# A four-layer hybrid decoder trunk: each block of 1024 tokens run as two interleaved lanes of 512

**Trace summary.** How to read it: one execution, slowest core, us unless ns; L and a number is a source line. 1 busy time by engine, 2 the same in 40 slices (tenths; PEclk the granted TensorE clock), 3 DMA queues, 4 the chain that set the end, 5 groups by cost and what they waited for, 6 DMA issues and landing times.

```text
span 4696.2 us, 60170 instructions; the slowest of 8 cores (4651.2 to 4696.2 us)
## 1 busy us (share of the span) xinstructions
PE 3623.7 (77%) x18708; PEld 1651.3 (35%) x18708; DVE 1678.8 (36%) x3343; ACT 1250.9 (27%) x1947; POOL 830.3 (18%) x554
## 2 busy tenths in 40 slices
PE   5989667968879687986769856697687698586985
PEld 2434223423324233433324423343233244242442
DVE  2331445243352324323343044422334531434315
ACT  3231223121241223213432033311313420313203
POOL 2111202120131202021220120202102201102011
PEclk8779878989989898997889977898798799798997
DMA  3237323732026332644125422263210245232451
GB/s 71 38 61 74 48 32 63 73 50 45 1 45 78 51 62 40 77 52 111 33 37 72 47 49 41 46 72 50 39 34 26 45 55 65 37 51 41 59 57 48
DMA packets 426016, 243.71 MB, mean 52 GB/s; under 512 B 269930, under 2 KB 421002, under 8 KB 425658
## 3 DMA queue, kind: packets, MB, share of 16 engines
q0 software_dynamic: 402720, 206.58, 33.7%
q1 hardware_dynamic: 22986, 33.28, 2.2%
HBM read 436.97 MB, written 12.32 MB: 96 GB/s over the span
## 4 chain that ended last, share of the span: by engine, by line
PE 64%; DVE 11%; DMA 10%; ACT 7%; issue 5%; POOL 2%; DVEq 0%; SPq 0%; ACTq 0%; POOLq 0%
PE PS L314 63%; DMA ring<-mlp_w_down 3%; DMA ring<-mlp_w_up 3%; DVE xT L290 3%; DVE xTb L302 2%; DVE arena L290 2%; POOL xT L290 1%; ACT L287 1%; ACT zb L287 1%; ACT xTb L287 1%; ACT tmpf L287 1%; PE PS L317 1%; POOL arena L290 1%; DMA ring<-ple_w_proj 1%; ACT msq L287 1%
## 5 line engine op out<-in xcount | busy, mean ns | idle before, releaser
L314 PE MATMUL PS<-xTb,ring 128*128 128x512 bf16 (+1 forms) x8960 | 1810.2, 358 | 624.9 <-DVE xTb L302 392.7
L314 PEld LDWEIGHTS PS<-xTb,ring 128*128 128x128 bf16 x8960 | 780.9, 101 | 1606.2 <-issue 916.9
L314 PE MATMUL PS<-arena,ring 128*128 128x512 bf16 (+1 forms) x6480 | 1214.1, 346 | 161.8 <-DMA ring<-mlp_w_down 63.1
L314 PEld LDWEIGHTS PS<-arena,ring 128*128 128x128 bf16 x6480 | 549.9, 99 | 823.5 <-issue 258.7
L290 DVE TENSOR_TENSOR arena<-tmpf,PS 128x512 bf16<-128x512 f32 (+1 forms) x736 | 437.1, 597 | 906.3 <-ACT tmpf L287 582.1
L287 ACT ACTIVATE tmpf<-PS 128x512 f32<-128x512 f32 (+1 forms) x880 | 445.7, 513 | 1046.9 <-PE PS L314 1010.3
L294 DVE SCALAR_TENSOR_TENSOR xT<-xT,PS 128x512 f32<-128x512 f32 (+1 forms) x320 | 185.5, 582 | 1118.9 <-PE PS L314 1118.7
L287 ACT ACTIVATE zb<-xT 128x2048 bf16<-128x2048 f32 (+1 forms) x80 | 123.3, 1572 | 954.6 <-DVE xT L294 954.6
L287 ACT ACTIVATE xT<-xT,P 128x512 f32<-128x512 f32 (+1 forms) x320 | 206.2, 719 | 406.8 <-DVE xTb L302 406.7
L290 POOL TENSOR_TENSOR zsq<-xT 128x2048 bf16<-128x2048 f32 (+1 forms) x80 | 236.4, 2963 | 384.8 <-DVE xT L294 376.9
L314 PE MATMUL PS<-arena 128*128 128x512 bf16 x1088 | 243.4, 380 | 29.3 <-DVE arena L300 29.3
(11 more groups left out here) (102 smaller groups left out, 1725.2 us busy)
## 6 DMA issues: line engine op xcount, KB each, us to landing
ring<-mlp_w_up POOLq DMA_DIRECT2D x64, 1024.0 KB, 8.9
ring<-mlp_w_down POOLq DMA_DIRECT2D x64, 1024.0 KB, 10.6
ring<-ple_w_gate POOLq DMA_DIRECT2D x16, 1024.0 KB, 8.4
ring<-d_w_in POOLq DMA_DIRECT2D x12, 1024.0 KB, 9.2
ring<-a_w_in POOLq DMA_DIRECT2D x8, 1024.0 KB, 12.3
ostg<-xp SPq DMA_DIRECT2D x16, 512.0 KB, 4.1
pstg<-pp SPq DMA_DIRECT2D x64, 128.0 KB, 2.7
ring<-c_w_in POOLq DMA_DIRECT2D x8, 1024.0 KB, 9.0
```

The source lines that it names most:

```text
L314: pg.add("pe", lambda: nc.tensor.matmul(out, lhsT=lhsT, rhs=rhs, start=start, stop=stop), [lhsT, rhs], [out])
```

**Timings so far.**

- two timed executions: 4675.25 and 4872.52 us
- profiled execution: 4697.33 us
- its span on the slowest core (all: 4651.2 to 4696.2): 4696.2 us
- granted TensorE clock of that core, mean: 0.870
- TensorE matmuls, busy: 3623.7 us (77%)
- VectorE, ScalarE, GpSimd, busy: 36%, 27%, 18%
- queue of the weight loads: moved, share of 16 DMA engines: 206.58 MB, 33.7%
- loads of mlp_w_up, mlp_w_down, each 1024 KB: 64 and 64
- their median time from issue to landing: 8.9 and 10.6 us

**Task.**

```python
for i in range(DEPTH):                     # DEPTH = 4, D_MODEL = 1024, D_FF = 4096
    ...                                    # mix = mixer i: chunked gMLP, causal pooling,
    ...                                    # conformer convolution, short convolution
    x = layer_norm(DEEPNORM_ALPHA * x + mix, prm['ln1_g'][i], prm['ln1_b'][i])
    hid = jnp.square(jax.nn.relu(x @ prm['mlp_w_up'][i]))
    x = layer_norm(DEEPNORM_ALPHA * x + hid @ prm['mlp_w_down'][i], prm['ln2_g'][i], prm['ln2_b'][i])
    x = x + (p[i] @ prm['ple_w_proj'][i]) * jax.nn.sigmoid(x @ prm['ple_w_gate'][i])
```

**Modification.** Each block's program becomes a generator, `lane_body(blk, lane)`, over 512 tokens. Two of them are run in turn, each up to its next `yield`, which stands after every stage. The arena is split in half between the lanes, and the carried state (`hcar`, `gcar`, `qcar`) goes from lane to lane. A projection now sees one token tile per call, so that each weight tile is loaded once per lane; its window is one tile. The squares of the LayerNorm move from GpSimd to ScalarE, and the part of its normalisation that GpSimd did moves to VectorE. A write that follows a read or a write of the same engine now also gets a wait (TensorE apart). `advance()` is also called in the loops of the mixers.

```diff
             if (not dma) and (not po["dma"]) and po["issuer"] == issuer:
-                if issuer == "pe" or p not in raw:
+                if issuer == "pe":
                     continue
...
             act(zb[:, hh * 4:(hh + 1) * 4, 0:n], zv, AF.Copy)
-            tt(zsq[:, hh * 4:(hh + 1) * 4, 0:n], zv, zv, ALU.mult, eng="pool")
+            act(zsq[:, hh * 4:(hh + 1) * 4, 0:n], zv, AF.Square)
...
-        cp(nmrs[:, 0:n], PS[:, bm, 0:n])
         yield
-        NPOOL = 3 if n == 512 else 0
+        NPOOL = 0
...
         if win is None:
-            win = max(1, (NSLOT - 1) // len(specs))
+            win = 1
...
-    for blk in range(2):
-        has_s = blk == 1
+    LANE_B = ARENA_B // 2
...
+    def lane_body(blk, lane):
+        has_s = blk == 1 and lane == 1
+        first = blk == 0 and lane == 0
         tok0 = blk * NPB
-        NC = NPB + (NS if has_s else 0)
-        ctp = [(0, 512), (512, 512)]
+        co = lane * 512
+        WL = 512 + NS
+        ctp = [(co, 512)]
         ctiles = ctp + ([(NPB, NS)] if has_s else [])
+        abase = lane * LANE_B
+        jr = range(lane * 4, lane * 4 + 4)
...
             proj([(wv(w_up[l]), 0, 8, rhs_x)], 32, evac_hid, ctiles)
+            yield
             proj([(wv(w_down[l]), 0, 32, lambda k, c0, n: hid[:, k, c0:c0 + n])], 8, evac_z, ctiles, tile_chunks=1,
-                 after_ct=lambda c0, n: ln(xT, c0, n, "ln2_g", "ln2_b", l * 8, out_f=xT, out_b=xTb))
-
+                 after_ct=lambda c0, n, l=l: ln(xT, c0, n, "ln2_g", "ln2_b", l * 8, out_f=xT, out_b=xTb))
+            yield
...
+    for blk in range(2):
+        gens = [lane_body(blk, 0), lane_body(blk, 1)]
+        while gens:
+            for g_ in list(gens):
+                try:
+                    next(g_)
+                except StopIteration:
+                    gens.remove(g_)
+    flush()
     return finish()
```

More of the change, by code:

```diff
@@ L219, in build @@
     ring = sb("ring", [128, NSLOT, SLOT_ELEMS], BF16)
-    ARENA_B = 66944
+    ARENA_B = 67584
     arena = sb("arena", [128, ARENA_B // 4])
@@ L223, in build @@
     zb = sb("zb", [128, 8, 512], BF16); zsq = sb("zsq", [128, 8, 512], BF16)
-    msq = sb("msq", [128, 512]); rstd = sb("rstd", [128, 512]); nmrs = sb("nmrs", [128, 512]); var = msq; sd = msq
+    msq = sb("msq", [128, 512]); rstd = sb("rstd", [128, 512]); var = msq; sd = msq
     P = sb("P", [128, PV_ROWS])
@@ L496, in store_rows, with __init__, __getitem__, lview @@
         dma("sp", dst, st_[0:nrows, :])
-    for blk in range(2):
-        has_s = blk == 1
+    LANE_B = ARENA_B // 2
+    class LV:
+        def __init__(self, ap, co):
+            self.ap = ap
+            self.co = co
+        def __getitem__(self, key):
+            key = list(key)
+            sl = key[-1]
+            key[-1] = slice(sl.start - self.co, sl.stop - self.co)
+            return self.ap[tuple(key)]
+    def lane_body(blk, lane):
+        has_s = blk == 1 and lane == 1
+        first = blk == 0 and lane == 0
         tok0 = blk * NPB
-        NC = NPB + (NS if has_s else 0)
-        ctp = [(0, 512), (512, 512)]
+        co = lane * 512
+        WL = 512 + NS
+        ctp = [(co, 512)]
         ctiles = ctp + ([(NPB, NS)] if has_s else [])
+        abase = lane * LANE_B
+        jr = range(lane * 4, lane * 4 + 4)
+        def lview(off, shape, dt):
+            return LV(aview(abase + off, shape, dt), co)
         def load_tokens(src_rows_ap, nrows, col):
@@ L515, in load_tokens @@
                 cp(xTb[:, hh * 4:(hh + 1) * 4, col:col + nrows], xT[:, hh * 4:(hh + 1) * 4, col:col + nrows])
-        for j in range(8 if "load1" not in DBG else int([d for d in DBG if d.startswith('n=')][0][2:])):
+        for j in jr:
             load_tokens(xp[tok0 + j * 128: tok0 + (j + 1) * 128, :], 128, j * 128)
-        if "load1" in DBG or "loadall" in DBG:
-            return finish()
         if has_s:
             load_tokens(xs[:, :], NS, NPB)
+        yield
         for l in range(nlayers):
             kind = l % 4
-            for j in range(8):
+            for j in jr:
                 dma("sp", pstg[:, j, :], pp[l, tok0 + j * 128: tok0 + (j + 1) * 128, :])
@@ L529, in build, with ln1 @@
                 dma("sp", pstg[0:NS, 8, :], psm[l, :, :])
+            def ln1(c0, n, l=l):
+                ln(xT, c0, n, "ln1_g", "ln1_b", l * 8, out_f=xT, out_b=xTb)
             if kind == 0:
-                vT = aview(0, [8, NCM], F32)
-                vtm = aview(8 * NCM * 4, [8, 1024], BF16)
-                usT = aview(8 * NCM * 4 + 16384, [8, NCM], BF16)
+                vT = lview(0, [8, WL], F32)
+                vtm = aview(abase + 8 * WL * 4, [4, 1024], BF16)
+                usT = lview(8 * WL * 4 + 8192, [8, WL], BF16)
                 W = wv(a_w_in)
@@ L549, in build @@
                             tr(PS[:, bk, q * 128:(q + 1) * 128], vT[:, h, j * 128:(j + 1) * 128], ident[:])
-                        cp(vtm[:, j, hh * 512:(hh + 1) * 512], PS[:, bk, :])
+                        cp(vtm[:, j - lane * 4, hh * 512:(hh + 1) * 512], PS[:, bk, :])
                         if last:
@@ L563, in evac_u @@
                         for jj in range(4):
-                            j = c0 // 128 + jj
+                            jl = (c0 - co) // 128 + jj
                             o = PS[:, bk, jj * 128:(jj + 1) * 128]
@@ L567, in evac_u @@
                             mm(o, ones1[0:1, :], bslo[0:1, m * 128:(m + 1) * 128], False, False)
-                            mm(o, vtm[:, j, m * 128:(m + 1) * 128], wsT[:, m, :], False, True)
+                            mm(o, vtm[:, jl, m * 128:(m + 1) * 128], wsT[:, m, :], False, True)
                         tt(usT[:, m, c0:c0 + n], ut[:, 0:n], PS[:, bk, 0:n], ALU.mult)
@@ L574, in build @@
                 proj([(W, 0, 8, rhs_x)], 8, evac_u, ctiles)
-                proj([(wv(a_w_out), 0, 8, lambda k, c0, n: usT[:, k, c0:c0 + n])], 8, evac_z, ctiles,
-                     after_ct=lambda c0, n: ln(xT, c0, n, "ln1_g", "ln1_b", l * 8, out_f=xT, out_b=xTb))
+                yield
+                proj([(wv(a_w_out), 0, 8, lambda k, c0, n: usT[:, k, c0:c0 + n])], 8, evac_z, ctiles, after_ct=ln1)
+                yield
             elif kind == 1:
[L579 to L587, removed]
+                HLl = 15 + 512
+                hext = lview(0, [8, 15 + WL], F32)
+                mixT = lview(0, [8, WL], BF16)
+                o1 = 8 * (15 + WL) * 4
+                tA = aview(abase + o1, [HLl], F32)
+                tB = aview(abase + o1 + HLl * 4, [HLl], F32)
+                o2 = o1 + 2 * HLl * 4
+                poolT = lview(o2, [8, WL], BF16)
                 hs = smallf
-                if blk == 0:
-                    memset(hext[:, :, 0:15], 0.0)
-                else:
-                    cp(hext[:, :, 0:15], hcar[:, :, :])
+                if first:
+                    memset(hext[:, :, co:co + 15], 0.0)
+                else:
+                    cp(hext[:, :, co:co + 15], hcar[:, :, :])
+                if has_s:
+                    spt = [ostgn(), ostgn()]
                     for rt in range(2):
-                        dma("sp", spt[0:120, rt, :], spool[rt * 120:(rt + 1) * 120, :])
+                        dma("sp", spt[rt][0:120, :], spool[rt * 120:(rt + 1) * 120, :])
                 def evac_h(m, c0, n, ps_):
@@ L601, in build @@
                 proj([(wv(b_w_in), 0, 8, rhs_x)], 8, evac_h, ctiles)
-                if blk == 0:
-                    cp(hcar[:, :, :], hext[:, :, HL - 15:HL])
+                cp(hcar[:, :, :], hext[:, :, co + HLl - 15:co + HLl])
+                yield
                 for m in range(8):
@@ L606, in build @@
                     w = 2 << g
-                    cur = hext[:, m, 0:HL]
+                    cur = hext[:, m, co:co + HLl]
                     bufs = [tA, tB]
@@ L613, in build @@
                         dst = bufs[step % 2]
-                        tt(dst[:, lo:HL], cur[:, lo:HL], cur[:, lo - sh:HL - sh], ALU.add)
+                        tt(dst[:, lo:HLl], cur[:, lo:HLl], cur[:, lo - sh:HLl - sh], ALU.add)
                         cur = dst
@@ L618, in build @@
                         step += 1
-                    stt(poolT[:, m, 0:NPB], cur[:, 15:HL], 1.0 / w, hext[:, m, 15:HL], ALU.mult, ALU.subtract)
-                    if blk == 0:
+                    stt(poolT[:, m, co:co + 512], cur[:, 15:HLl], 1.0 / w, hext[:, m, co + 15:co + HLl], ALU.mult, ALU.subtract)
+                    if first:
                         fx = small2[:, m, 0:15]
@@ L626, in build @@
                         for rt in range(2):
-                            mm(PS[:, bk, rt * 8:(rt + 1) * 8], spt[0:120, rt, m * 128:(m + 1) * 128],
+                            mm(PS[:, bk, rt * 8:(rt + 1) * 8], spt[rt][0:120, m * 128:(m + 1) * 128],
                                sel[0:120, g * 8:(g + 1) * 8], True, True)
@@ L632, in build @@
                 if has_s:
-                    store_rows(plp[:, :], lambda m: hext[:, m, HL - 15:HL], 15)
```

(83 more changed lines are left out.)

**Effect.** The edit cost 2.4% of the run time.

The changed kernel took 4796.73 us (median of 11 executions) against 4675.11 us (median of 10) before: a ratio of 1.0243, 95% interval [1.0209, 1.0278]. It is slower by some 2.4%.

The account below looks back on a forecast made before the run. It took TensorE as limited by its waits, above all for LayerNorm, with the down projection becoming DMA-bound: 4697 - 460 - 110 - 270 + 480 + 110 = 4447. It predicted 4445 us, 8 times in 10 between 4180 and 4700.

Parts of the forecast that it names:

- the lanes' added waits on one engine: All engines but TensorE: waits on an engine's own earlier work, claimed to lie off the path, with no term in the sum.
- LayerNorm waits, -460: TensorE's LayerNorm waits, some 710 us: the other lane's matmuls cover them, 250 us stay exposed, 460 us come off.
- Loads behind the LayerNorm on GpSimd, -110: Up projection: GpSimd is left with only loads, so the 113.2 us of waits for mlp_w_up nearly go, minus 110 us.
- The clock, -270: Whole kernel: fewer gaps raise TensorE's clock, winning back 270 of roughly 370 us that the lower level costs.
- The down projection, +480: Doubled loads at 12 us each against 7.0 us of matmuls make it DMA-bound: plus 60 us in each of eight passes.
- Stages with two weight tiles, +110: Three slots fetch only one tile ahead: some 8 us at 8 more pairs, 3 us at 16 gate pairs, plus 110.
- The chance of 0.19 for slower: Eight cores' doubled reads slow each other: down loads 15 us, up loads over 7, time near 4850 us; slower 0.19.

**Why the prediction was wrong.**

The forecast was 4445 us, faster, from a sum of -460, -110, -270, +480 and +110 us; the kernel took 4797 us, 2.4% longer than before.

**The main cause, which the sum lacked.** The prediction put "the lanes' added waits on one engine" off the path, and set no term for the convolution over 31 taps, though the change halves the tokens for which each set of tap matrices is built. There lie 178 us: the two stages went from 241 to 419 us. Before, VectorE wrote 31 tap matrices (identities scaled by a tap's weights, as TensorE's operand) in 6.7 us, hidden behind 62 matmuls of 13.4 us. With the added wait for the write directly ahead, whose 64-byte block each write shares at its edge, each took 0.355 us, 11 us for 31, and a lane has only 31 matmuls (6.7 us) to put over them. With the wait taken from these writes alone the kernel took 0.9916 of the time before, 0.033 less than the changed one, and the stages 281.5 us: all of the slowdown and more. With the taps built once for both lanes and the waits kept it took 1.0073, and the stages 280.8. With the waits alone, and no lanes, the same stages took 281 us. It takes both to make 419.

**LayerNorm waits, -460 forecast.** The prediction let one lane's matmuls cover all of the other lane's LayerNorm but its first two steps. The waits on the lines that were meant (xTb from both engines, zb, zsq, and the arena tiles) went from 709 to 605 us, 104 less. The direction was right, the size not. The new order did cover the LayerNorm that a matmul needs: TensorE's waits for a row of xTb that the waiting matmul reads, written by VectorE, fell from 325.8 to 69.2 us. (They fell as far, to 69.1, in the run without lanes whose projections take one token tile at a time and whose LayerNorm is off GpSimd.) What took their place are waits of one lane for the other lane's LayerNorm, of whose output the matmul reads nothing. The kernel finds dependences per 64-byte block, and a row of xTb has 2080 bytes, 32.5 blocks, so in every odd row the border between the two token tiles lies inside a block. By the program's own dependences, set beside the trace, 257.7 of the 326.9 us for xTb are such waits (54 of 66), against 66.9 of 392.7 us (15 of 36) before. The head of an up projection of the changed kernel, VectorE and then TensorE, shows one:

```profile
255.81 5.64 DVE L290 TENSOR_TENSOR xT<-xT,PS 128x512 f32<-128x512 f32 x8
261.37 0.68 DVE L290 TENSOR_TENSOR arena<-tmpf,PS 128x512 bf16<-128x512 f32 x1
261.97 5.64 DVE L290 TENSOR_TENSOR xT<-xT,PS 128x512 f32<-128x512 f32 x8
267.53 0.68 DVE L290 TENSOR_TENSOR arena<-tmpf,PS 128x512 bf16<-128x512 f32 x1
268.13 1.91 DVE L302 TENSOR_SCALAR xTb<-xT,P 128x512 bf16<-128x512 f32 x4
...
269.27 4.45 PE L314 MATMUL PS<-xTb,ring 128*128 128x512 bf16 x12 [13.60 <-DVE xTb L302]
```

The matmul at 269.27 belongs to the first lane and reads row 1 (counted from 0); it had stood 13.60 us and started 0.14 us after the second xTb write of the second lane's LayerNorm, that of row 1. No run took the shared block away, so what this would give back is open. Part of it would stay: VectorE, in program order, let only two evacuations of PSUM through among sixteen normalising operations in 12.4 us. And a bare LayerNorm takes long: 27 us from its first step to the last normalising one, as the chain of waits shows it in the run with the taps built once:

```profile
1293.24 1.90 ACT zb L287
...
1319.16 0.70 DVE arena L290
```

**Loads behind the LayerNorm on GpSimd, -110.** The wait did go, 113.2 to 0.4 us, but it had run beside a wait for the LayerNorm. With the LayerNorm off GpSimd alone the kernel was 1.8% slower, and the up stages 69 us longer. The move pays only by keeping doubled loads on time: with one load per token tile it took the ratio from 1.0399 to 1.0006.

**The clock, -270.** The mean granted clock rose only from 0.870 to 0.886. TensorE's busy time, which was to fall, rose from 3624 to 3755 us, all of it on the matmuls of the convolution (243 to 382 us). They show as busy while they wait for their operand, and the granted clock fell there from 1.00 and 0.99 to 0.94 and 0.89.

**The down projection, +480.** It cost 72 us. The mechanism (this stage alone becomes bound by its loads: TensorE waited 110.8 us for them, 63.1 before) holds for the first block, where the four passes went from 443 to 543 us, 25 each in place of 60. The four of the second block were charged alike, as the reading that TensorE is never idle in this stage came from one stretch of the first block; but they had taken 144 us each already, with the sample tokens, and went from 577 to 549 us. The size of a load was far off too. The prediction took a DMA share of 0.84 for a load of 14 us as 12 us of occupied engines. But in the changed kernel the share reads 1.43, and no engine can be occupied more than all the time: packets overlap, and the share adds them up. Measured, 16 loads took 132 to 144 us in the first block, 8.2 to 9.0 us each. The Trainium skill, page "DMA: Bandwidth & Descriptors", section "Specifications", names 512 B as the smallest transfer for full rate. The trace agrees: mlp_w_down arrives in rows of 128 bf16 numbers, 256 B, and its 1024 KB took 15.7 us to land where mlp_w_up's, in rows of 1024 B, took 10.5.

**Stages with two weight tiles, +110.** The waits for d_w_in, c_w_in and ple_w_proj went from 45.5 to 128.6 us, 83 more: about right.

In sum, all but the convolution came out at 74 us less (+72 down, +33 up, -178 the rest) where the prediction had 250 less, and the convolution brought 178 that it didn't have. The chance of 0.19 for slower rested on loads that cost 15 us in the down projection; they cost under 9.

**What to carry to other kernels.**

When a change halves the work per pass, list every operand that is rebuilt or reloaded per pass, not only the weights, and set its building time against the half that is left: here 31 tap writes went from hidden behind 62 matmuls to pacing 31. A dependence search by blocks also finds neighbours that share no byte. Before adding a kind of wait, look at which instruction it will wait for, and let tiles that are written one after another, or used by different lanes, begin on a border of a block: here two unaligned tiles made each tap write wait for the one ahead, and one lane's matmuls for the other lane's LayerNorm. How much an aligned kernel would gain was not measured. And a DMA share read from a profile is no occupancy; take the rate of a load-bound stage from the spacing of loads, and remember that moving work off the engine that issues loads and adding loads are one decision, since either alone cost time here.

**What the hardware showed that had not been expected.**

A wait of VectorE for its own write directly ahead cost 0.19 us on each 128x128 bf16 write: they came 0.355 to 0.358 us apart with it, in three kernels, and 0.165 without it, in two, where nothing else held them (31 in 5.13 and in 5.12 us), while the recorded duration of one stayed near 0.25. So without the wait a write starts 0.08 to 0.09 us before the one ahead has ended, and with it 0.10 us after. In the changed kernel both are seen: of the first writes of a group, which carry no such wait, 31 of 32 start before the end of the instruction ahead. What a wait costs that was fulfilled long ago was not measured. The Trainium skill, page "VectorE: DVE Perf Modes", section "The DRAIN you can't avoid", reports eight copies equally fast with a semaphore after each and after the last only, and concludes that the semaphore costs nothing extra. These short writes differ, since they overlap when nothing keeps them apart (31 in 5.13 us at 0.25 us each), and the wait ends the overlap; the measurement decides here.

GpSimd's loads of 1024 KB in 256-byte rows went out 8.2 to 9.0 us apart with several in flight, though each took 15.7 us (median) to land.
